# Mamba decay stages: rounded one-hot products over a rounded part and a rest, subtraction inside the exponential, three groups of lead

## The diff under test

The sums AC are copied into a rounded view on 128 rows (four copies of 32), and rows 32 to 63 and 96 to 127 are replaced by the rest, AC minus its rounding. A one-hot product over 64 rows of rounded type then adds part and rest. The same is done for EA, of which only columns 128 to 319 are now made and spread, with one product for two heads from a table of one-hot columns (`pick2`), and evicted two tiles at a time by ScalarE and VectorE in turn. In the scan VectorE takes the smaller of the spread sum and the row's own sum in one operation for four heads; the subtraction is the bias of the exponential, which is now four operations. The lead grows from two groups to three. The transposes of x no longer wait for HT; those of B do.

```diff
@@ stage_mamba_decay, scalar
-            s.activation(EA, AC, ACT.Exp).then_inc(*act_did.tick("ea"))
+            s.activation(EA[:, P:T], AC4[0:64, P:T], ACT.Exp).then_inc(*act_did.tick("ea"))
+            act.wait_ge(*act_did.at("ea"))
+            s.activation(EAS[0:64, P:T], EA[:, P:T], ACT.Copy).then_inc(*act_did.tick("eas"))
...
-            for f in range(MT):
-                act.wait_ge(*pe_did.at("eab", f))
-                s.activation(EAB[:, f, :], k.bank(f % 4, T), ACT.Copy).then_inc(*act_did.tick("eab", f))
+            for q in range(0, MT // 2, 2):
+                act.wait_ge(*pe_did.at("eab", q))
+                s.activation(EAB[:, 2 * q:2 * q + 2, P:T], pair_of(q), ACT.Copy).then_inc(*act_did.tick("eab", q))
@@ stage_mamba_decay, vector
+            for i in range(4):
+                r = slice(MH * i, MH * i + MH)
+                ins = v.tensor_copy(pick[r, :], k.const("ident", r)[:, r])
+            ins.then_inc(*vec_did.tick("pick"))
+            vec.wait_ge(*vec_did.at("pick"))
+            v.tensor_copy(pick2[0:64, :].rearrange("p (a b) -> p a b", b=64), bc(pick[0:64, :].bitcast(F32), 64)).then_inc(*vec_did.tick("pick2"))
             vec.wait_ge(*act_did.at("ln"))
...
+            vec.wait_ge(*act_did.at("eas"))
+            v.tensor_tensor(EAS[MH:64, P:T], EA[MH:64, P:T], EAS[MH:64, P:T].bitcast(F32), ALU.subtract)\
+                .then_inc(*vec_did.tick("eas"))
+            v.tensor_copy(ACS, AC4).then_inc(*vec_did.tick("ac_hi"))
+            vec.wait_ge(*vec_did.at("ac_hi"))
+            for i in (1, 3):
+                r = slice(MH * i, MH * i + MH)
+                ins = v.tensor_tensor(ACS[r, :], AC4[r, :], ACS[r, :].bitcast(F32), ALU.subtract)
+            ins.then_inc(*vec_did.tick("ac_lo"))
...
+            v.tensor_scalar(TN[:, 0:2, :], k.ps[:, 6, 96:160].rearrange("p (a b) -> p a b", a=2), -1.0, None, ALU.mult)
+            v.tensor_scalar(TN[0:64, 2, :], k.ps[0:64, 6, 160:192], -1.0, None, ALU.mult).then_inc(*vec_did.tick("tm"))
+            for q in range(1, MT // 2, 2):
+                vec.wait_ge(*pe_did.at("eab", q))
+                v.tensor_copy(EAB[:, 2 * q:2 * q + 2, P:T], pair_of(q)).then_inc(*vec_did.tick("eab", q))
@@ stage_mamba_decay, tensor
-            for f in range(MT):
-                if f >= 4:
-                    pe.wait_ge(*act_did.at("eab", f - 4))
-                for h in (2 * f, 2 * f + 1):
-                    r = slice(64 * (h % 2), 64 * (h % 2) + 64)
-                    ins = mm(k.bank(f % 4, T)[r, :], k.const("ident")[0:MH, h:h + 1].to_broadcast([MH, 64]), EA, start=True, stop=True)
-                ins.then_inc(*pe_did.tick("eab", f))
+            pe.wait_ge(*vec_did.at("eas"))
+            for q in range(MT // 2):
+                if q >= 4:
+                    pe.wait_ge(*(vec_did if q % 2 else act_did).at("eab", q - 4))
+                for i in range(2):
+                    f = 2 * q + i
+                    ins = mm(pair_of(q)[:, i, :], pick2[0:64, f * P:(f + 1) * P], EAS[0:64, P:T], start=i == 0, stop=True,
+                             skip_group_check=True)
+                ins.then_inc(*pe_did.tick("eab", q))
@@ stage_mamba_scan, tensor
                 if c:
                     pe.wait_ge(*vec_did.at("y", c - 1, 7))
-                    if c < 3:
-                        pe.wait_ge(*vec_did.at("HT", c - 1))
                 for f in range(MT):
                     ins = nc.tensor.transpose(k.ps[0:n, f // 4, (f % 4) * P:(f % 4 + 1) * P], XBC[:, f, tok], k.const("ident"))
                 ins.then_inc(*pe_did.tick("xt", c))
+                if c:
+                    pe.wait_ge(*vec_did.at("HT", c - 1))
...
-                    for i in range(4):
-                        r = slice(MH * (i % 2), MH * (i % 2) + MH)
-                        h = MH * (i % 2) + 4 * q + i
-                        ins = mm(k.ps[0:n, 4 + q % 2 * 2 + i % 2, i // 2 * P:i // 2 * P + n], k.const("ident", r)[:, h:h + 1].to_broadcast([MH, n]),
-                                 AC[r, tok], start=True, stop=True)
+                    for i in (0, 2, 1, 3):
+                        r, h = slice(64 * (i // 2), 64 * (i // 2) + 64), 4 * q + i
+                        ins = mm(k.ps[0:n, 4 + q % 2 * 2 + i // 2, i % 2 * P:i % 2 * P + n], pick[r, h:h + 1].to_broadcast([64, n]),
+                                 ACS[r, tok], start=True, stop=True)
...
-                for q in range(10):
+                for q in range(8 + AHEAD):
                     if q < 8:
                         seg(q)
-                    if q >= 2:
-                        outputs(q - 2)
+                    if q >= AHEAD:
+                        outputs(q - AHEAD)
@@ stage_mamba_scan, scalar
-                    s.activation(SEG[q % 4][0:n, :, 0:n], SEG[q % 4][0:n, :, 0:n], ACT.Exp).then_inc(*act_did.tick("e", c, q))
+                    for i in range(4):
+                        m = SEG[q % 4][0:n, i, 0:n]
+                        ins = s.activation(m, m, ACT.Exp, bias=TN[0:n, c, 4 * q + i:4 * q + i + 1])
+                    ins.then_inc(*act_did.tick("e", c, q))
@@ stage_mamba_scan, vector
-                    for i in range(4):
-                        ins = v.tensor_scalar(SEG[q % 4][0:n, i, 0:n], k.ps[0:n, 4 + q % 2 * 2 + i % 2, i // 2 * P:i // 2 * P + n],
-                                              TM[0:n, 3 + c, 4 * q + i:4 * q + i + 1], 0.0, ALU.subtract, ALU.min)
-                    ins.then_inc(*vec_did.tick("seg", c, q))
+                    two = lambda a: a.rearrange("p (a b) t -> p a b t", a=2)
+                    v.tensor_tensor(two(SEG[q % 4][0:n, :, 0:n]),
+                                    k.ps[0:n, 4 + q % 2 * 2:6 + q % 2 * 2, 0:256].rearrange("p a (b t) -> p a b t", b=2)[:, :, :, 0:n],
+                                    two(bc(TM[0:n, 3 + c, 4 * q:4 * q + 4], n)), ALU.min).then_inc(*vec_did.tick("seg", c, q))
```

More of the change, by code:

```diff
@@ L198, in __init__ @@
         self.arena_address = nc.sbuf_base - 4 * ARENA
-        self.views = 0
+        self.views = {}
         self.w_hi = self.rounded(ARENA - 2 * SPLIT * C, SPLIT, 8, P)
@@ L243, in rounded @@
         assert offset + n <= self.arena_size and offset % 8 == 0, (offset, shape)
-        self.views += 1
-        a = self.nc.alloc_sbuf_tensor_at(f"rounded{self.views}", [P, n], F32R, offset=self.arena_address + 4 * offset)[:, :]
+        if (offset, n) not in self.views:
+            self.views[offset, n] = self.nc.alloc_sbuf_tensor_at(f"rounded{len(self.views) + 1}", [P, n], F32R,
+                                                                 offset=self.arena_address + 4 * offset)
+        a = self.views[offset, n][:, :]
         if len(shape) == 2:
@@ L2311, in _ @@
                 split.lo(vec, 16 + i + SPLIT)
+MB_ACS = MB["REST"] + 2048 * 5 + 1024 + 2304
+MB_PICK = MB_ACS + T
+assert MB_ACS % 8 == 0 and MB["EA"] % 8 == 0
 def stage_mamba_decay(k):
@@ L2318, in stage_mamba_decay @@
     AC4, DT4 = k.at(MB["AC"], T), k.at(MB["DT"], T)
-    AC, DT, EA, TE = (k.at(MB[n], T, rows=MH) for n in ("AC", "DT", "EA", "TE"))
-    TM = k.at(MB["TM"], 9, MH)
+    AC, DT, TE = (k.at(MB[n], T, rows=MH) for n in ("AC", "DT", "TE"))
+    TM, TN = k.at(MB["TM"], 9, MH), k.at(MB["DT"], 3, MH)
+    ACS, EAS, pick = k.rounded(MB_ACS, T), k.rounded(MB["EA"], T), k.rounded(MB_PICK, MH)
+    NE = T - P
     EE = k.at(MB["EE"], 10, MH)
@@ L2325, in stage_mamba_decay @@
     t2 = k.at(o + 3 * T, T)
+    EA = k.at(o + 4 * T, T, rows=64)
+    pick2 = k.rounded(o + 5 * T, 2048)
+    pair_of = lambda q: k.bank(q % 4, 2 * NE).rearrange("p (a b) -> p a b", a=2)
     with nc.Block() as block:
@@ L2367, in _ @@
                 ins = v.tensor_copy(TM[0:64, 3 * i + 2, :], k.ps[0:64, 6, 96 * i + 64:96 * i + 96])
-            ins.then_inc(*vec_did.tick("tm"))
+            v.tensor_scalar(TN[:, 0:2, :], k.ps[:, 6, 96:160].rearrange("p (a b) -> p a b", a=2), -1.0, None, ALU.mult)
[3 more added lines that the diff above has]
+                v.tensor_copy(EAB[:, 2 * q:2 * q + 2, P:T], pair_of(q)).then_inc(*vec_did.tick("eab", q))
         @block.tensor
@@ L2398, in stage_mamba_scan @@
     prompt_out = k.sem("ssm_prompt_out")
-    XBC, Y, AC = k.at(MB["XBC"], 24, T), k.at(MB["Y"], MT, T), k.at(MB["AC"], T)
+    XBC, Y = k.at(MB["XBC"], 24, T), k.at(MB["Y"], MT, T)
+    ACS, pick, TN = k.rounded(MB_ACS, T), k.rounded(MB_PICK, MH), k.at(MB["DT"], 3, MH)
     TM, EE = k.at(MB["TM"], 9, MH), k.at(MB["EE"], 10, MH)
@@ L2417, in stage_mamba_scan @@
     span = [(0, P), (P, P), (TP, 64)]
+    AHEAD = 3
     with nc.Block() as block:
```

## The computation

```python
def step(h, inp):
    x_q, dt_q, b_q, c_q = inp
    acum = jnp.cumsum(dt_q * a_gr, axis=1)
    seg = acum[:, :, None] - acum[:, None, :]
    lmat = jnp.exp(jnp.where(causal, seg, -jnp.inf))
    xdt = x_q * dt_q[..., None]
    cb = jnp.einsum('bign,bjgn->bijg', c_q, b_q)
    y = jnp.einsum('bijgr,bjgrp->bigrp', cb[..., None] * lmat, xdt)
    y = y + jnp.einsum('bign,bgrpn->bigrp', c_q, h) * jnp.exp(acum)[..., None]
    to_end = jnp.exp(acum[:, -1:] - acum)
    h = h * jnp.exp(acum[:, -1])[..., None, None] \
        + jnp.einsum('bjgn,bjgrp->bgrpn', b_q, xdt * to_end[..., None])
    return h, y
```

## The kernel as it stood

| | us |
|---|---|
| median of three runs | 2778.77 (2774.82 to 2780.4) |
| the profiled execution | 2774.72, span 2772.9 |
| decay stage, spread of EA (1623.75 to 1641) | TensorE busy throughout, granted clock 0.50 |
| chunk 0, eight groups, about 1648 to 1669 | one group each 2.2 us; TensorE busy 9.87 of 10 us at clock 0.50 between 1656 and 1666 |
| chunk 1, about 1681 to 1709 | one group each 3.36 us; TensorE busy 6.0 of 6 us at clock 0.50 between 1684 and 1690 |
| chunk 2, about 1722 to 1736 | one group each 1.24 us |
| rounded products of 320 columns elsewhere | starts 0.147 us apart |

### Profiler output for the unedited kernel

How to read it: one execution, slowest core, us unless ns; L and a number is a source line. 1 busy time by engine, 2 the same in 40 slices (tenths; PEclk the granted TensorE clock), 3 DMA queues, 4 the chain that set the end, 5 groups by cost and what they waited for, 6 DMA issues and landing times. The chain is left out here.

```text
span 2772.9 us, 48893 instructions
## 1 busy us (share of the span) xinstructions
PE 2462.6 (89%) x21191; PEld 2196.8 (79%) x21191; DVE 1511.1 (54%) x2446; ACT 1036.4 (37%) x1767; POOL 151.4 (5%) x191
## 2 busy tenths in 40 slices
PE   5989989997867999899998987579998979989999
PEld 4779769997545777789998965169997778958998
DVE  6476456544334767756434846365645666545543
ACT  3533134433323444445324641044432622324532
POOL 0000210000010000000000123400000000030000
PEclk8999889999868999999999976589999889979999
DMA  3320024434102122134433420524442321012442
GB/s 140 113 86 4 37 88 141 152 138 166 36 1 76 40 75 77 39 107 152 152 137 126 152 81 16 203 86 138 151 152 93 136 77 48 8 62 107 152 152 95
DMA packets 44565, 276.79 MB, mean 100 GB/s; under 512 B 5264, under 2 KB 5296, under 8 KB 14144
## 3 DMA queue, kind: packets, MB, share of 16 engines
q1 hardware_dynamic: 44112, 273.03, 27.7%
q0 software_dynamic: 240, 0.64, 0.1%
HBM read 257.40 MB, written 16.24 MB: 99 GB/s over the span
## 5 line engine op out<-in xcount | busy, mean ns | idle before, releaser
L337 PE MATMUL banks<-rounded,rounded 128*128 128x320 f32 x3184 | 1010.7, 317 | 72.5 <-DVE rounded L353 50.3
L338 PE MATMUL banks<-rounded,rounded 128*128 128x320 f32 x3184 | 993.8, 312 | 0.0
L339 PE MATMUL banks<-rounded,rounded 128*128 128x320 f32 x3184 | 993.4, 312 | 0.0
L327 DVE TENSOR_TENSOR rounded<-weight_ring,rounded 128x1024 fp32r<-128x1024 f32 x398 | 487.9, 1228 | 558.3 <-ACT rounded L320 558.2
L337 PEld LDWEIGHTS banks<-rounded,rounded 128*128 128x128 f32 x3184 | 607.8, 191 | 91.7 <-DVE rounded L353 55.6
L338 PEld LDWEIGHTS banks<-rounded,rounded 128*128 128x128 f32 x3184 | 608.1, 191 | 4.1 <-issue 0.2
L339 PEld LDWEIGHTS banks<-rounded,rounded 128*128 128x128 f32 x3184 | 607.2, 191 | 0.0
L320 ACT ACTIVATE rounded<-weight_ring 128x1024 fp32r<-128x1024 f32 x398 | 420.8, 1060 | 433.3 <-PE banks L339 406.1
L1081 PE MATMUL banks<-arena 64*64 64x64 f32 x4032 | 138.5, 220 | 9.4 <-PEq L709 6.6
L522 ACT ACTIVATE arena<-banks 128x320 f32<-128x320 f32 x128 | 55.9, 437 | 233.5 <-PE banks L339 233.5
L1081 PEld LDWEIGHTS banks<-arena 64*64 64x64 f32 x4032 | 128.2, 136 | 15.8 <-issue 13.7
(11 more groups left out here) (392 smaller groups left out, 2952.7 us busy)
## 6 DMA issues: line engine op xcount, KB each, us to landing
weight_ring<-in_panels SPq DMA_DIRECT2D x207, 1024.0 KB, 4.7
arena<-in_pages SPq DMA_DIRECT2D x64, 320.0 KB, 3.4
arena<-in_ssm SPq DMA_DIRECT2D x8, 1024.0 KB, 8.1
out_ssm_sample<-arena SPq DMA_DIRECT2D x8, 1024.0 KB, 5.3
arena<-in_wkv SPq DMA_DIRECT2D x2, 2048.0 KB, 8.3
out_wkv_sample<-arena SPq DMA_DIRECT2D x4, 1024.0 KB, 3.8
consts<-in_consts SPq DMA_DIRECT2D x1, 1704.5 KB, 9.8
residual<-in_x SPq DMA_DIRECT2D x1, 1280.0 KB, 5.8
```

Of the source, the lines that this page charges most:

```text
L327: self.k.nc.vector.tensor_tensor(self.k.w_lo[:, i % SPLIT], self.raw(i), self.k.w_hi[:, i % SPLIT].bitcast(F32), ALU.subtract)\
L337: mm(out, hi, x_hi, start=start, stop=False)
L338: mm(out, hi, x_lo, start=False, stop=False)
L339: return mm(out, lo, x_hi, start=False, stop=stop)
```

## On the chip

The edit saved 1.3% of the run time.

The change made the kernel faster. On the prediction's chip session the ratio to the kernel before is 0.9867, with a 95% interval of 0.9855 to 0.9878; of the 2775.61 us median before that is 2738.7 us, 37 us less. The changed kernel's own five runs have a median of 2743.25 us. In a second session the ratio was 0.9863 (0.9846 to 0.9879), 2739.82 against 2778.73 us. One of the first five executions took 5565.47 us, with TensorE's commonest product at a mean of 579 ns where the kernel before has 317 and VectorE's and ScalarE's operations as long as before; it is left out of the ratio. The trace read here is of the second session, 2743.53 us, span 2741.3.

What follows compares the result with a forecast made beforehand. The prediction took TensorE to set the pace where the change acts, with VectorE setting the decay stage's new end. Decay 13, scan groups 11 and removed waits 6 summed to 30 us, so 2749 us, range 2741 to 2761.

Steps and rivals of the forecast that it cites:

- TensorE's clock: Decay stage: products priced at one column a cycle of the half clock; no term for a change of clock.
- the groups of four heads: Scan: cheaper spread and one VectorE operation, five or six groups a chunk; 4.3, 3.7 and 2.7 us, 11 in all.
- The groups' lengths: Scan: a group should cost 1.6 us in chunk 0, 2.7 instead of 3.36 in chunk 1, 1.0 instead of 1.24 in chunk 2.
- The third group of lead: Scan: counted only as the shorter drain, included in the 11 us, with no size of its own.
- The decay stage: Decay: 16 rounded products of 192 columns replace 64 instructions of 320, 0.16 us each, 2.6 together; 13 us less.
- the forecast end of 1628: Decay: VectorE's rests, TM copies and four evicted pairs set the end, near 1628 instead of 1641.5.
- The transposes ahead of the state's write: Scan: transposes of x run beside the writing of HT, removing VectorE's waits of 2.12 and 3.78 us, 6 in all.
- Four short exponentials: Scan, ScalarE: about 0.8 us for 0.63, staying under the group's time.
- VectorE's side: Scan: VectorE's four operations become one of about 0.7 us.
- The strongest way to a slower kernel: Short rounded products with broadcast weights cost 0.6 us each instead of 0.13, lengthening groups, for 2790 us; chance of slower 0.02.

## Review

### Why the prediction was wrong: a term left out for TensorE's clock and one not sized for the lead

**The main cause of the gain** is the spread of the decays in the decay stage: 13.5 of the 31.9 us that the traces show, from 17.33 us of TensorE work with nothing beside it to 3.73. With the old spread alone put back the kernel took 2755.12 us for 2739.82.

**The sum.** The prediction was 2749 us, a gain of 30, with 2741 as its lower end. Measured by the ratio the kernel takes 2738.7 us, 37 less, below that end. The 10.3 us between 2749 and 2738.7 are of three kinds. Some 3.2 are the base: the gain was taken from a median of 2778.77 us of three runs, and that of five is 2775.61. Some 1.9 lie in the changed stages, which give back 31.9 us in the traces for a forecast of 30. The other 5.1 (7.0 by the medians of the second session) are not located. Unchanged stages ahead of the change begin it anywhere from 1612.8 to 1621.3 us in seven executions, only one usable execution of each kernel has a trace, and the traced one of the kernel before is shorter than its median while that of the changed kernel is longer.

**The step that failed in the traced stages: the groups of four heads, 11 us with the shorter drain.** The drain is the end of a chunk, when the last groups pass with no new ones behind them. The forecast was 4.3, 3.7 and 2.7 us for the three chunks, and the scan gave 12.3 beside the 6.1 of the transposes. By chunk, with the transposes taken off as the run that undid them alone shows them, that is 6.15, 3.7 and 2.4 us, so the surplus is in chunk 0. The sum had no term for a change of TensorE's granted clock. The four state products at chunk 0's end went from 5.65 us to 3.70 with none of their instructions changed, 1.95 us; without it chunk 0 gives 4.2.

**The groups' lengths were close, and their reason holds in part.** Groups of 1.6, 2.7 and 1.0 us were forecast, and they took 1.67, 2.83 and 0.98. The step put this down to TensorE's spread falling from eight instructions to four. With the eight float32 instructions put back and all else kept, a group took 2.2 us again in chunk 0 and 1.24 in chunk 2, and the chunks were 2.4 and 1.0 us longer: there the step is right. Chunk 1 was 3.7 shorter, because it ran at the full clock in that execution, so its part isn't shown. The kernel took 2745.94 us, 6.1 more by the medians, with intervals that overlap.

**The third group of lead: named, but given no size.** It stood in the forecast as "the shorter drain included". With only the lead of two groups put back the changed stages took 97.3 us in the trace for 88.9, 8.4 more, and the kernel took 2750.05 us. An estimate of under 2 us for it, made before that run, missed as well. It asked only whether the chain of one group fits into two steady groups. It does in most, but the last spread goes out 1.95 us later, TensorE then waits for GpSimd in the last groups, and the state products behind them run partly at half clock: 5.01 and 4.93 us for 3.70. So 1.31 of chunk 0's 1.95 us of cheaper state products hang on the lead. The worths of single parts don't add up to the whole, as each was measured with the others in place.

**The decay stage: right, with two details off.** The forecast was 13 us. The stage went from 27.00 to 13.53 us, and to 27.00 again with the old spread put back. A rounded product of 192 columns took 0.23 us (3.73 us for 16, at granted clock 0.50) where 0.16 was forecast at one column a cycle, and VectorE, forecast as what sets the end, was no more than one eviction behind TensorE. The end came 13.2 us after the stage's start, where the forecast end of 1628 means 13.1: TensorE's longer products took the place that VectorE's work was to have, so the time of that end was met by luck.

**The transposes ahead of the state's write: right.** Forecast 6 us from two waits of VectorE of 2.12 and 3.78 us. With the wait alone put back the changed stages grew by 6.1 us in the trace (the timed median by 10.9; the rest isn't seen in the trace), and waits of 2.12 and 3.46 us came back.

**ScalarE: the price was mis-sized, outside the sum.** Four short exponentials were put at 0.8 us and took 1.28, where the one long one took 0.63. One line of the groups of the changed kernel, by shape:

```profile
L2585 ACT ACTIVATE arena<-arena 128x128 f32<-128x128 f32 x64 | 19.8, 390 | 14.6 <-DVE arena L2633 14.6
```

Each one takes 390 ns for 128 elements, which is much more than a quarter of 0.63 us. The Trainium skill, "ScalarE: Activation LUTs", in "What ACT_TABLE_LOAD costs", gives about 280 ns plus 0.833 ns an element for an activation with a bias from a tensor, 387 ns here. The trace agrees, and as consecutive ones overlap, they start about 0.30 us apart. This keeps ScalarE under the group's 1.67 us, as forecast. It does lengthen the chain of a group by 0.65 us. VectorE's side was right: 0.69 us for one operation of 512 elements instead of 1.13 for four. The Trainium skill, "VectorE: DVE Perf Modes", in "The TRN2 errata — SBUF-src ops pay a fixed extra latency per instruction", has (N+151)/0.96 ns for adding two float32 tensors, 691 ns at 512; the trace has about 686 for taking the smaller of two, one of them in PSUM. With the subtraction alone put back the changed stages were 2.1 us longer: 2.5 more in chunk 1, where VectorE has four other operations a group, 0.3 more in chunk 2, and 0.7 less in chunk 0, where the transposes ahead of the groups happened to run at a higher clock.

**TensorE's clock was taken as fixed, and is not.** The prediction took the half clock of the loops as given, and no change of it elsewhere. Chunk 1's loop was at 0.51 or 0.52 before and after, and at 1.00 in the one trace with the float32 spread put back, where a group's float32 parts took 0.66 to 0.71 us instead of 1.12 to 1.23. The state products of both chunks took 3.70 us in all five traces with a lead of three groups, and for a lead of two 5.65 and 3.70 in the kernel before, 5.01 and 4.93 with the lead alone put back. What makes the clock rise in one and not in the other isn't settled by these runs.

**The strongest way to a slower kernel** was that short rounded products with broadcast weights would be dear, 0.6 us each. They took about 0.15 us at half clock (0.61 us from the start of four to the start of what follows), half of the float32 ones (1.16 us for four).

### What to carry to other kernels

A stretch in which one engine works alone without a gap gives back what is taken from it almost one for one (13.5 us of a forecast 13); a loop of five engines in balance does not, and there each part is worth what the others leave. A change of TensorE's clock in a neighbouring stage belongs in the range, if not in the sum: here it was 1.95 us before and after, and 3.7 in one execution. For a queue with lead, count the start and the end of every short run of groups, not only whether the chain fits the steady state: with eight groups a chunk, a third group of lead was worth 8.4 us over three chunks, 2.5 of it the clock of the products behind the loops. When an operation is split to move work to another engine, take each part's price from a row of that size: four exponentials of 128 elements took 1.28 us, and the one of 512 took 0.63.

### What was not expected of the hardware

TensorE's granted clock stood at 0.50 through stretches in which it was busy without a gap (17.00 of 17 us over the float32 spread of EA, 9.87 of 10 in chunk 0's loop of the kernel before), and at 1.00 over 16 us in which it was busy 13.45, in a kernel that differs by the spread of the sums alone. So a busy TensorE is no sign of its full clock, and the clock of one stage can differ by a factor of two between executions of nearly the same program: that run's chunk 1 was 3.7 us shorter with more TensorE work in it. Whether the undone part or the execution did it, one trace doesn't show.

A rounded product over 64 rows with 128 broadcast columns cost half of the two-instruction float32 one over 32 rows (0.15 and 0.29 us), so instruction for instruction they cost the same. Neither keeps to the pace of the long ones: the 64 instructions of 320 columns in 17.33 us come to 0.85 ns a column, which would be 0.11 us for 128 columns and 0.16 for 192, where the rounded ones took 0.15 and 0.23 at the same granted clock of 0.50. What the rest of their time is isn't shown.
